# State product added ahead of the convolution's inputs, and the second block's tokens turned in three quarters of the first unit

**Profile.** One profiled execution on the slowest core, in us unless ns is written; L12 is line 12 of the kernel. 1 busy time (PEld: TensorE's weight loads), 2 busy tenths in 40 slices (PEclk: granted clock), 3 DMA queues, 4 the chain that ended last, 5 costly groups with the idle time before them and its releaser, 6 DMA issues.

```text
span 1678.0 us, 31232 instructions; the slowest of 8 cores (1664.8 to 1678.0 us)
## 1 busy us (share of the span) xinstructions
PE 1608.2 (96%) x10385; PEld 951.3 (57%) x10385; DVE 1158.6 (69%) x1940; ACT 701.1 (42%) x1353; POOL 322.5 (19%) x246
## 2 busy tenths in 40 slices
PE   5999999999999999999999999999999999999995
PEld 4777777664444444444577777776544444445442
DVE  3678777777656555667878788786776556556677
ACT  3566666562211111123377777766522111112233
POOL 2111222100460000002512221120007300000044
PEclk9999999999999999999989999999999999999998
DMA  9960000643460331142160000007413620220022
GB/s 143 161 197 14 14 14 14 102 114 97 88 96 19 51 51 26 26 76 42 19 105 2 1 14 2 2 5 135 122 53 63 114 38 14 51 51 1 13 92 110
DMA packets 49543, 98.52 MB, mean 59 GB/s; under 512 B 2736, under 2 KB 36584, under 8 KB 43244
## 3 DMA queue, kind: packets, MB, share of 16 engines
q0 software_dynamic: 8208, 56.89, 20.8%
q1 hardware_dynamic: 41180, 39.63, 7.6%
HBM read 135.43 MB, written 17.97 MB: 91 GB/s over the span
## 4 chain that ended last, share of the span: by engine, by line
PE 73%; DVE 10%; issue 6%; ACT 6%; DMA 2%; POOL 2%; DVEq 0%; ACTq 0%; another core or an unknown queue 0%; POOLq 0%; SPq 0%
PE ps L707 27%; PE ps L682 26%; PE ps L571 10%; PE ps L649 6%; PE ps L658 1%; DVE R L1271 1%; DVE ST L1266 1%; DMA WIN<-w_in 1%; DVE STMP L1372 1%; DVE ST L1265 1%; ACT Q L1040 1%; DMA S0f<-sh 1%; ACT R L1069 1%; DVE GG L1342 1%; POOL STMP L1679 1%
## 5 line engine op out<-in xcount | busy, mean ns | idle before, releaser
L682 PE MATMUL ps<-XT,F 128*128 128x512 bf16 (+1 forms) x2560 | 489.5, 349 | 2.0 <-ACT XT L1087 2.0
L707 PE MATMUL ps<-F,HID 128*128 128x512 bf16 x2176 | 486.6, 381 | 3.4 <-DVE HID L1603 2.3
L1213 ACT ACTIVATE SQ<-ps 128x512 f32<-128x512 f32 (+1 forms) x320 | 170.0, 533 | 703.9 <-PE ps L682 698.0
L571 PE MATMUL ps<-XTc,WIN 128*128 128x256 bf16 (+1 forms) x3264 | 373.0, 272 | 3.9 <-DVE STMP L1372 2.4
L1603 DVE SCALAR_TENSOR_TENSOR HID<-ps,SQ 128x512 bf16<-128x512 f32 (+2 forms) x320 | 196.6, 617 | 255.6 <-ACT SQ L1213 253.0
L682 PEld LDWEIGHTS ps<-XT,F 128*128 128x128 bf16 x2560 | 230.4, 98 | 242.6 <-issue 12.6
L707 PEld LDWEIGHTS ps<-F,HID 128*128 128x128 bf16 x2176 | 212.2, 98 | 257.4 <-issue 18.9
L571 PEld LDWEIGHTS ps<-XTc,WIN 128*128 128x128 bf16 x3264 | 311.1, 99 | 49.8 <-issue 7.6
L1575 DVE TENSOR_TENSOR R<-ps,R 128x512 f32<-128x512 f32 x408 | 276.6, 688 | 66.7 <-PE ps L707 65.7
L649 PE MATMUL ps<-WOUT,MIX 128*128 128x512 bf16 x512 | 113.4, 380 | 4.0 <-DVE MIX L1379 3.0
L1699 POOL TENSOR_TENSOR R<-R,LNB 128x1024 f32<-128x1024 f32 x32 | 80.7, 2544 | 189.4 <-PE ps L682 157.7
(11 more groups left out here) (170 smaller groups left out, 1435.2 us busy)
## 6 DMA issues: line engine op xcount, KB each, us to landing
F<-w_ff POOLq DMA_DIRECT2D x32, 1024.0 KB, 15.1
WIN<-w_in POOLq DMA_DIRECT2D x14, 1024.0 KB, 16.5
R<-xp SPq DMA_DIRECT2D x16, 512.0 KB, 18.4
S0f<-sh SPq DMA_DIRECT2D x32, 256.0 KB, 3.0
hs<-S0f SPq DMA_DIRECT2D x32, 256.0 KB, 2.4
yp<-R SPq DMA_DIRECT2D x16, 512.0 KB, 2.6
XTc<-xtp POOLq DMA_DIRECT2D x8, 512.0 KB, 6.0
WOUT<-w_out POOLq DMA_DIRECT2D x2, 2048.0 KB, 46.8
```

What stands on the lines that cost most here:

```text
L571: ins = pe.matmul(ps[t.bank][:, k * n:(k + 1) * n], lhsT=WIN[blk][:, dk, col:col + 128], rhs=x[:, dk, 0:n], start=dk == 0, stop=dk == 7)
L682: ins = pe.matmul(ps[t.bank][:, 0:128 * k], lhsT=F1[f][:, dk, fc * 128:(fc + 1) * 128], rhs=XT[b][:, dk, 0:128 * k], start=dk == 0, stop=d ...
L707: ins = pe.matmul(ps[t.bank][:, 0:512], lhsT=hid[:, fk, j * 128:(j + 1) * 128], rhs=F2[f][:, fk, half * 512:(half + 1) * 512], start=u == ...
L1213: act.activation(out=SQ[fc % 2][:, 0:128 * k], in_=ps[t.bank][:, 0:128 * k], func=AF.Square).then_inc(sq_done, 1)
```

**Timings so far.**

- time, median of 2 runs: 1677.64 us (1675.58 to 1679.7)
- profiled execution, its own time: 1679.58 us
- its span on the slowest core (6): 1678.0 us
- spans of the 8 cores: 1664.8 to 1678.0 us
- mean granted TensorE clock: core 6: 0.983, core 7: 0.981, the others 0.989 to 0.994
- PE busy: 1608.2 us (96%)
- VectorE busy: 1158.6 us (69%)
- ScalarE busy: 701.1 us (42%)
- GpSimd busy: 322.5 us (19%)

**Task.**

```python
proj = x @ w_in                      # q | f | i | g | B | C | h
def step(s_prev, inp):               # over chunks of tokens, per head, state 128x128
    ...
    s_new = exp(b_last)[..., None] * s_prev + einsum('bshk,bshv->bhkv', k_dec, vc)
    return s_new, o_inter + o_intra
o = o * rsqrt(mean(o * o)) * onorm_g * silu(g)
u = gate_c * h
conv_out = sum(conv_w[j] * full[:, j:j + t_len] for j in range(3))
mix = concatenate([o, gate_b * conv_out]) @ w_out
x = layer_norm(ALPHA * x + mix)
hid = square(relu(x @ w_ff1))
x = layer_norm(ALPHA * x + hid @ w_ff2)
```

**Change tried.** Two edits. In each round of the mixer, VectorE's `state_add` of the first tile now stands ahead of `conv_inputs` of the first half. And a table says after which quarter each of the eight pieces of the next block is turned: in unit 0 three after the first quarter, three after the second, two after the third, none after the fourth; in units 1 and 2 as before. TensorE, ScalarE and the bank plan read the same table, so the banks are dealt anew from there on.

```diff
+TURNED = {0: ((0, 1, 2), (3, 4, 5), (6, 7), ()), 1: ((0, 1), (2, 3), (4, 5), (6, 7)), 2: ((0, 1), (2, 3), (4, 5), (6, 7))}
...
@@ plan_banks
                 t.take("f1", (l, c, b, fc), 4 * FBLOCKS[b][1], 25)
                 if m < 3:
-                    for dk in (2 * fc, 2 * fc + 1):
+                    for dk in TURNED[m][fc]:
                         t.take("fx", (l, b + 1, dk), 4, 12)
@@ ScalarE
                         if m < 3:
-                            ff_transposed(l, b + 1, (2 * fc, 2 * fc + 1))
+                            ff_transposed(l, b + 1, TURNED[m][fc])
@@ VectorE
+                    state_add(l, i)
                     conv_inputs(l, s, 0, NS)
-                    state_add(l, i)
                     state_decay(l, s, 1, i1)
                     conv_taps(l, s, 0, NS)
                     state_add(l, i1)
```

**After the run.** New time over old: 0.991, so faster.

The changed kernel takes 1663.75 us (median of 11 runs), the kernel before 1677.46 us over the 10 runs measured with it; the ratio is 0.991, 95% interval 0.9892 to 0.9927, so it is faster by 12 to 18 us. Two executions of each kernel took 1791.69 to 1945.95 us, those after the change with four cores at a mean granted clock of 0.82 and 0.90, and the ratio leaves these four out.

A forecast was written before the change was run, and what follows sets the result against it. The prediction took TensorE, busy 96% of the span, as the bound, so only its idle moments could be won: 7 + 1 + 2 = 10 us at most, taken as 9, so 1677.6 - 9 = 1668.6 us, range 1662 to 1675.

The forecast's parts named there:

- main step: Mixer rounds: moving VectorE's state product add ahead of U wins about 7 us of Sb waits and about 1 of bank waits.
- the chain comes forward and the wait for the state goes: Mixer rounds: the add starts 1.84 us earlier, Sb follows, TensorE's wait at the outputs goes, and U hardly moves.
- The size of this term: TensorE's waits for Sb, 7.9 us, counted nearly whole as about 7; bank waits, 2.4 us, counted half as about 1.
- the bank waits behind the second add: TensorE's 11 waits for a bank the state product's add had not yet emptied, 2.4 us: half won, about 1 us.
- The turning, 2 us: End of feed-forward's first unit: with nothing turned in the fourth quarter, TensorE's two waits for ScalarE's last tokens go, 2 us.
- What comes back, 1 us: Other waits return a little, with banks dealt anew and core 6 at mean clock 0.983: 10 us at most, taken as 9.

**Why the prediction was right in direction and range, and half the size in its main step.**

**The main cause.** The gain is the state chain's. In each of the mixer's rounds TensorE stood before the second tile's outputs, because the state it needed came late: VectorE's add of the state product was queued behind the convolution's U, and VectorE stood 1.23 us waiting for ScalarE's copy Q of U's input. With the add ahead of U, the rounds shrink from 35.2 to 35.8 us to 34.0 to 34.3 in layer 0, and from about 36.9 to 36.0 in layer 1; over both layers 18.3 us on a core at full clock. With the add moved alone the rounds have these lengths to 0.2 us; with the turning alone they do not move. In the executions in which every core kept a mean clock of 0.989 or more, the kernel before took 1669.42 to 1673.47 us, the one with the add moved alone 1655.47 (one execution), and the one with the turning alone 1671.59 to 1674.16. The Trainium skill, "PSUM — Partial Sum Buffer", section "Engine vs sequencer instructions", says that the queues of ScalarE, VectorE and GpSimd are strictly first in, first out. This trace agrees: in one round of layer 0 on core 6 of the kernel before, the first tile's state product was complete at about 274.64 us, and VectorE stood idle from 276.04 to 277.27, with the add next behind U, before it took the add up at 277.88.

**That the chain comes forward and the wait for the state goes: right.** The prediction had the add start 1.84 us earlier and U not delayed. On core 0, counted from the start of the state product, the add starts 2.06 us earlier (1.87 us after it in place of 3.93), Sb ends 1.91 us earlier, and U starts 0.06 us earlier; it still waits 0.64 us for the same Q. Copying Q earlier on ScalarE, in the old order of VectorE, also took the stall at the outputs away (layer-0 rounds 34.05 to 34.70 us, layer-1 rounds 36.0 to 36.1 after the first) and won 14.6 of the 18.3 us, which shows that the wait for Q was the greater part of the fault. And a second U in front of the add, which delayed it by 0.79 us, lengthened the rounds by 0.72 us in layer 0 and 0.87 in layer 1 in the mean.

**The size of this term: the step that failed.** The prediction took 7 + 1 = 8 us for the chain, from the listed waits for Sb and for the bank that the add empties; it measured 18.3. Three things were lost on the way:

- The waits were read on core 6, the slowest, as 7.9 us in 12 waits. Core 0, at full clock in the rounds, has more of them in the same kernel before. Core 6 lacks four of these stalls, at about 102 and 247 us, during and soon after stretches in which its granted clock was 0.81. The waits of core 0 (total us, times, longest):

```profile
PE ps L625 <- ACT Sb L1027: 10.1, 14, 1.4
...
PE ps L571 <- DVE STMP L1372: 2.8, 13, 0.5
```

- A wait in this list starts at the end that the profile gives the matmul before it, and that end lies 0.16 us behind the moment at which the next matmul could start (sixteen matmuls: 1.91 us by the row, 1.75 us from start to start). A stall of 1.16 us is listed as 1.00, one of 0.34 as 0.18. That is 27 x 0.16 = 4.3 us, and 10.1 + 2.8 + 4.3 = 17.2 us, close to the 18.3 measured. (For core 6, with 23 stalls, the same correction gives 7.9 + 2.4 + 3.7 = 14.0 us.) The list of the weight loads on core 0, whose idle time counts from the end of the weight load before and not from that of the matmul, has 13.6 us for the same 14 stalls, in place of 10.1:

```profile
PEld ps L625 <- issue: 13.6, 14, 1.6
```

  The Trainium skill, "Perfetto Trace Analysis", section "Tensor Engine Instruction (MATMUL, LD_WEIGHTS)", states that a TensorE instruction's end in the profile is estimated from its size and not observed; the 0.16 us here agree with that.
- The prediction counted of the bank waits behind the second add, 2.4 us, only 1. All but 0.2 us went.

**The turning, 2 us: wrong.** The prediction had both waits of TensorE for ScalarE's last tokens, at the first matmul of the MLP's second unit, go for nothing in return. The waits went, and unit 0 did shrink, from 12.66 to 11.49 us in both layers; but in layer 0 unit 1 grew from 18.60 to 20.30, with the turning alone as with the full change: a loss of 0.5 us in place of a gain of 1. The prediction looked at ScalarE, which has room, and left out VectorE. Counted from the start of unit 0 on core 0, VectorE began the key mask of the second unit at 17.13 us before and at 18.01 us after. The key mask of the kernel before, of the kernel after, and the matmul that waits for it:

```profile
346.50 0.34 DVE L1547 TENSOR_SCALAR KM<-KTOKS,GMS 128x512 bf16<-128x512 bf16 x1
```

```profile
337.58 0.34 DVE L1549 TENSOR_SCALAR KM<-KTOKS,GMS 128x512 bf16<-128x512 bf16 x1
...
338.07 0.38 PE L740 MATMUL ps<-VTOKS,KM 128*128 128x128 bf16 x4 [1.56 <-DVE KM L1549]
```

(Unit 0 starts at 329.37 before and at 319.57 after.) The two pieces turned earlier hold back the third and fourth quarters' matmuls by their own 0.87 us (8 transposes, start to start), and VectorE's train of HID (the squared hidden values), sample state, statistics and KM, which runs on with gaps of 0.25 us at most, hangs on the third. So KM comes 0.88 us later, and TensorE, which would have been early, waits 1.56 us. With that KM made ahead of the statistics the unit came down only to 19.84 us, with waits for VectorE's next results in its place; that VectorE's work as a whole bounds the pair of units is an inference from this. In layer 1, unit 1 varies from 18.6 to 22.8 us between cores, in part by a wait for a loaded sample state that both kernels show. But its shortest length is 18.60 us in the kernel before and with the add moved alone, and 19.94 to 19.96 in the two kernels with the turning; so there too at least the 1.17 us of unit 0 is given back.

**What comes back, 1 us: not seen.** No stage of the mixer gave anything back, and the rest of the MLP has the same lengths to 0.1 us on cores at full clock. On the slower die the profiled span fell by 14.1 us in the mean of its four cores (1672.3 to 1658.2) against 17.8 on the other, where two cores show a lower mean clock after (0.985 and 0.986) than before (0.989 and 0.991); whether the change has a part in that was not tested.

**The number.** The predicted 1668.6 us, within 1662 to 1675, is 5 us above the 1663.75 measured. That it came so near is in part luck, as errors offset each other: the chain won 10.3 us more than its term, nothing came back (1 us), while the turning lost 0.5 us in place of winning 2, and the slower die won 3.7 us less than the other. 9 + 10.3 + 1 - 2.5 - 3.7 = 14.1 us, and the medians differ by 13.7.

**What to carry to other kernels.**

On an engine that works in order, an instruction that waits for something late should not stand ahead of one whose input is ready and which others wait for; the mark in the trace is an idle time before the first with the other's input already complete. Size a stall of TensorE by the spacing of starts, against the same group in a round without a stall, and on a core at full clock; the list of waits was here a lower bound. Before work is moved earlier on TensorE, ask which later matmul it pushes back and what hangs on that matmul on the other engines.

**What was not expected of the hardware.**

A stall behind a group of sixteen matmuls of 256 columns is listed 0.16 us too short, whatever its length (1.16 as 1.00, 0.34 as 0.18); over 27 stalls that is a third of the waits' sum. And on one chip most executions of the same programs had pairs of cores at a mean granted clock of about 0.975, in the profiled ones by a single stretch of some 160 us at 0.82, while other cores kept 1.00 there; that is 20 us of time, more than the change is worth, so these kernels can be told apart only by stage lengths on cores at full clock and by the executions without such a stretch.
